# Value tiles of sample attention multiplied between the halves of a weight unit

**Profile.** How to read it: one execution, slowest core, us unless ns; L and a number is a source line. 1 busy time by engine, 2 the same in 40 slices (tenths; PEclk the granted TensorE clock), 3 DMA queues, 4 the chain that set the end, 5 groups by cost and what they waited for, 6 DMA issues and landing times.

```text
span 1557.4 us, 27023 instructions
## 1 busy us (share of the span) xinstructions
PE 1508.3 (97%) x11064; PEld 1422.2 (91%) x11064; DVE 821.5 (53%) x1054; ACT 571.4 (37%) x748; POOL 265.3 (17%) x370
## 2 busy tenths in 40 slices
PE   9999999899999999999999999999999999999995
PEld 9998777677777899999999999999999999999995
DVE  6668987674264767544444444444444433343434
ACT  6333333325554435333333333333333323232323
POOL 7976756420160000000000000000000000000101
PEclk9999999999999999999999999999999999999998
DMA  7545799989669444444444444444444444444442
GB/s 261 181 162 190 263 354 350 366 314 352 251 227 385 151 148 150 149 150 149 148 148 148 148 148 148 149 149 149 150 150 149 150 150 151 149 150 149 149 149 81
DMA packets 82130, 296.59 MB, mean 190 GB/s; under 512 B 9856, under 2 KB 10496, under 8 KB 81664
## 3 DMA queue, kind: packets, MB, share of 16 engines
q1 hardware_dynamic: 82048, 295.43, 56.2%
HBM read 289.31 MB, written 5.43 MB: 189 GB/s over the span
## 4 chain that ended last, share of the span: by engine, by line
PE 87%; DVE 7%; DMA 3%; ACT 2%; issue 1%; DVEq 0%; SPq 0%; ACTq 0%
PE ps L1777 20%; PE ps L1775 20%; PE ps L1776 20%; PE ps L1680 6%; PE ps L1682 5%; PE ps L1681 5%; DMA kv<-in_cv 3%; PE ps L1488 2%; PE ps L1514 2%; DVE wlo L864 1%; PE ps L1727 1%; PE ps L1726 1%; PE ps L1728 1%; DVE tm L915 1%; PE ps L1461 1%
## 5 line engine op out<-in xcount | busy, mean ns | idle before, releaser
L1124 DVE TENSOR_TENSOR wlo<-raw,whi 128x1024 fp32r<-128x1024 f32 x264 | 325.2, 1232 | 519.9 <-ACT whi L754 519.8
L754 ACT ACTIVATE whi<-raw 128x1024 fp32r<-128x1024 f32 x264 | 279.9, 1060 | 613.1 <-PE ps L1777 608.6
L1777 PE MATMUL ps<-xh,wlo 128*128 128x320 f32 x1400 | 432.6, 309 | 0.0
L1775 PE MATMUL ps<-xh,whi 128*128 128x320 f32 x1400 | 432.6, 309 | 0.0
L1776 PE MATMUL ps<-xl,whi 128*128 128x320 f32 x1400 | 432.6, 309 | 0.0
L1775 PEld LDWEIGHTS ps<-xh,whi 128*128 128x128 f32 x1400 | 262.8, 188 | 0.0
L1777 PEld LDWEIGHTS ps<-xh,wlo 128*128 128x128 f32 x1400 | 262.8, 188 | 0.0
L1776 PEld LDWEIGHTS ps<-xl,whi 128*128 128x128 f32 x1400 | 262.8, 188 | 0.0
L1680 PE MATMUL ps<-xh,whi 128*128 128x320 f32 x768 | 249.8, 325 | 10.6 <-DVE wlo L864 7.4
L1682 PE MATMUL ps<-xh,wlo 128*128 128x320 f32 x768 | 239.2, 311 | 0.0
L1681 PE MATMUL ps<-xl,whi 128*128 128x320 f32 x768 | 239.2, 311 | 0.0
(11 more groups left out here) (280 smaller groups left out, 1484.2 us busy)
## 6 DMA issues: line engine op xcount, KB each, us to landing
raw<-in_w_gu SPq DMA_DIRECT2D x176, 512.0 KB, 3.5
raw<-in_w_dn SPq DMA_DIRECT2D x88, 512.0 KB, 3.5
raw<-in_w_in SPq DMA_DIRECT2D x80, 512.0 KB, 5.1
kv<-in_ck SPq DMA_DIRECT2D x80, 512.0 KB, 7.6
kv<-in_cv SPq DMA_DIRECT2D x80, 512.0 KB, 7.4
raw<-in_w_out SPq DMA_DIRECT2D x32, 512.0 KB, 3.5
x<-in_xt SPq DMA_DIRECT2D x8, 320.0 KB, 8.1
out_kv<-z SPq DMA_DIRECT2D x2, 1280.0 KB, 9.8
```

What stands on the lines that cost most here:

```text
L754: act.activation(whi[:, j % SPL, :], raw[:, j % RAW, :], ACT.Copy).then_inc(S["w_hi"], 1)
L1124: v.tensor_tensor(wlo[:, j % SPL, :], raw[:, j % RAW, :], whi[:, j % SPL, :].bitcast(F32), ALU.subtract) \
L1775: t_.matmul(out, whi[:, slot, w], ah[:, k, :], start=(k == 0), stop=False)
L1777: last = t_.matmul(out, wlo[:, slot, w], ah[:, k, :], start=False, stop=(k == 2 * units - 1))
```

**Timings so far.**

| what | value |
|---|---|
| time before, median of 3 runs | 1554.68 us (1552.64 to 1554.78) |
| the profiled execution's own time | 1559.2 us |
| its span in the profile | 1557.4 us |
| TensorE (PE) busy | 1508.3 us, 97% |
| VectorE (DVE) busy | 821.5 us, 53% |
| ScalarE (ACT) busy | 571.4 us, 37% |
| HBM traffic over the span | 189 GB/s |

**Task.**

```
xn = rmsnorm(x, g_mix_norm)
z = xn @ w_in                      # 320 tokens x 2048 @ 2048 x 5120
q, k, v, u, h, gb, gc = split(z)
o_att = attend(q, k, v)            # prompt: 256 tokens; samples: 8 x 8 tokens over the cache
y_ssm = ssm_mixer(u); y_conv = gb * conv3(gc * h)
x = x + concat(norm(o_att), norm(y_ssm), norm(y_conv)) @ w_out
x = x + (silu(xn2 @ w_gate) * (xn2 @ w_up)) @ w_down
```

**Change tried.** The multiplications of value tiles move from the end of a unit to its middle, and the scores stay at the end. Each sample starts one slot earlier (36 instead of 37 for the first), its values begin 7 slots after its start instead of 6, and so stand in the same slots as before; its output is turned at step 12 instead of 11. The transposes of the first eight probability tiles come behind the scores of the slot, and fall in a slot that also has values in its middle. In the order of loads a slot's values stand ahead of its keys. Two slots with late work move (58 and 60 to 57 and 61), and the reloads of `x1` are issued one quarter at a time.

```diff
-LATE_SLOTS = (58, 60)
+LATE_SLOTS = (57, 61)
-START_OF = (37, 43, 49, 55, 61, 67, 73, 79)
+START_OF = (36, 42, 48, 54, 60, 66, 72, 78)
+TURN, VALUES, OUTPUT = 5, 7, 12
-SAMPLE_SLOT = START_OF[-1] + 12
+SAMPLE_SLOT = START_OF[-1] + OUTPUT + 1
...
         for s in range(SLOTS):
-            here = [("k", b, i, half) for i in range(KN) for b in batches(s, i) for half in range(2)]
-            here += [("v", b, j, 0) for b in range(DEC_BATCH) for j in range(KEY_TILES) if START_OF[b] + 6 + j // 2 == s]
+            here = [("v", b, j, 0) for b in range(DEC_BATCH) for j in range(KEY_TILES) if START_OF[b] + VALUES + j // 2 == s]
+            here += [("k", b, i, half) for i in range(KN) for b in batches(s, i) for half in range(2)]
...
                 if s == N_IN:
                     sy.wait_ge(S["m_ready"], NC)
                     sy.wait_ge(S["po_done"], 3)
-                    for c in range(2):
-                        sy.dma_start(x1[:, 4 * c:4 * c + 4, :], a["xt"][:, 4 * c:4 * c + 4, :]).then_inc(S[f"x_back{c}"], 16)
+                    load_x(0)
+                if s == N_IN + 2:
+                    load_x(1)
                 if s == PROMPT0 + 17:
                     sy.wait_ge(S["po_done"], NF)
                     sy.wait_ge(S["po_moved"], NF)
-                    for c in range(2, 4):
-                        sy.dma_start(x1[:, 4 * c:4 * c + 4, :], a["xt"][:, 4 * c:4 * c + 4, :]).then_inc(S[f"x_back{c}"], 16)
+                    load_x(2)
+                if s == PROMPT0 + 18:
+                    load_x(3)
...
 (TensorE, middle of the unit)
                 for r in prompt_pair(s, 0):
                     prompt_scores(r)
+                for j in range(0, KEY_TILES, 2):
+                    for b in batches(s, VALUES + j // 2):
+                        values(b, j)
+                        values(b, j + 1)
...
 (TensorE, end of the unit)
-                for b in batches(s, 11):
+                for b in batches(s, OUTPUT):
                     if b >= LATE:
                         turn_output(b)
-                for b in batches(s, 6):
+                for b in batches(s, TURN + 1):
                     turn_probabilities(b, 2)
-                for b in batches(s, 5):
-                    turn_probabilities(b, 0)
-                    turn_probabilities(b, 1)
                 for step in range(KN):
                     for b in batches(s, step):
                         scores(b, step)
-                for step in range(6, 11):
-                    for b in batches(s, step):
-                        values(b, 2 * step - 12)
-                        values(b, 2 * step - 11)
+                for b in batches(s, TURN):
+                    turn_probabilities(b, 0)
+                    turn_probabilities(b, 1)
                 for r in prompt_pair(s - 2, 0):
                     prompt_output(r)
                 for r in prompt_pair(s, 1):
                     turn_prompt(r)
```

More of the change, by code:

```diff
@@ L376, in fills @@
                 middle.append((5, ("sum", 2)))
-            for b in batches(s, 11):
+            for b in batches(s, OUTPUT):
                 if b >= LATE:
                     end.append((4, ("turn", b)))
-            for b in batches(s, 6):
+            for b in batches(s, TURN + 1):
                 end.append((7, ("pt", b, 2)))
-                end.append((4, ("av", b)))
-            for b in batches(s, 5):
-                end += [(6, ("pt", b, 0)), (7, ("pt", b, 1))]
-            for step in range(5):
+            for step in range(KN):
                 for b in batches(s, step):
                     end.append((6, ("score", b, step)))
+            for b in batches(s, VALUES):
+                middle.append((4, ("av", b)))
+            for b in batches(s, TURN):
+                end += [(6, ("pt", b, 0)), (7, ("pt", b, 1))]
             for r in prompt_pair(s - 2, 0):
@@ L410, in build @@
         KV_AT = {key: n for n, key in enumerate(KV_ORDER)}
-        TURNS = sorted(range(DEC_BATCH), key=lambda b: LATE_SLOTS[b] + 1.5 if b < LATE else START_OF[b] + 11)
+        TURNS = sorted(range(DEC_BATCH), key=lambda b: LATE_SLOTS[b] + 1.5 if b < LATE else START_OF[b] + OUTPUT)
         def released(key):
@@ L462, in load_kv, with load_x @@
                 sy.dma_start(kv[:, n % KV, :], src).then_inc(KV_IN[n % KV], 16)
+            def load_x(c):
+                sy.dma_start(x1[:, 4 * c:4 * c + 4, :], a["xt"][:, 4 * c:4 * c + 4, :]).then_inc(S[f"x_back{c}"], 16)
             def at_slot(s):
@@ L698, in _ @@
                     act.activation(sqa[:, 4 * c:4 * c + 4, 0:SEQ], z[:, ZQ + 4 * c:ZQ + 4 * c + 4, 0:SEQ], ACT.Square).then_inc(S["sq_ready"], 1)
-                for b in batches(s, 11):
+                for b in batches(s, OUTPUT):
                     if b >= LATE:
                         move_output(b)
-                for b in batches(s, 6):
+                for b in batches(s, TURN + 1):
                     probabilities(b, 2)
-                for b in batches(s, 5):
+                for b in batches(s, VALUES + 4):
+                    scale_output(b)
+                for b in batches(s, TURN):
                     probabilities(b, 0)
@@ L726, in _ @@
                     act.activation(ah[:, :, SEQ:NT], zg[:], ACT.Copy).then_inc(S["a_hi"], 1)
-                for b in batches(s, 10):
-                    scale_output(b)
                 for b in batches(s, -1):
```

**Effect.** Change in run time: +0.37%.

The changed kernel takes 1562.18 us (median of 6 runs, 1560.87 to 1563.06) where the kernel before takes 1554.73 us (median of 6 runs, 1552.64 to 1558.76): ratio 1.0037, 95% interval 1.0022 to 1.0052. It is slower by 3.4 to 8.1 us. The profiled execution after took 1563.06 us, with a span of 1561.3 us.

What follows compares the result with a forecast made beforehand. TensorE, busy 97% of the span, was taken to bound the kernel; 9.5 us of waits removed against 9 us added gave -0.5 us, with some 0.7 us for smoother traffic: 1553.5 us, range 1546 to 1560.

Steps and rivals of the forecast that it cites:

- 10.2 us gained: TensorE's waits: 9.5 us for value tiles and two banks taken off, and some 0.7 us for smoother traffic.
- 9 us added: TensorE's weight stream and prompt slots: 4 us for splits and 5 us for transposes waiting on score masks.
- the change was to save 3.0 us more: TensorE's two bank waits: the late value multiplication's 1.7 us and the prompt transpose's 1.3 us, both taken off whole.
- Waits for value tiles would go: TensorE's waits for value tiles from the cache, 7.5 us: 6.5 us go, as tile places return later.
- smoother traffic: Some 0.7 us gained for smoother traffic, beside the removed waits.
- The late work's wait: A late value multiplication's 1.7 us wait for a bank of transposed probabilities goes, as late slots move from the transposes.
- the prompt transposes' wait for a bank of sample probabilities: A transpose of prompt probabilities waits 1.3 us for a bank that sample probabilities held; all of it goes.
- Each split costs 0.22 us: Values alone between halves split the weight stream in about 22 slots, some 5 stretches vanish: 0.22 us times 18, 4 us.
- The transposes meet a bank still being masked: In eight prompt slots, with no values behind the scores, transposes wait 0.67 us each for the score mask, 5 us.
- The way in which the prediction said it would fail: VectorE reaches masks late, each of eight stalls doubles, projections wait, cache waits stay in part: 1561 us; slower had 0.30.

**Why the prediction was wrong.**

The prediction was 1553.5 us, no change, as the balance of 10.2 us gained (waits for value tiles and for two banks) and 9 us added (splits of the weight stream, waits for score masks). The kernel came to 1562.2 us, ratio 1.0037 (1.0022 to 1.0052), 3.4 to 8.1 us slower.

The main cause of the slower time is the new place of the value products: with them in the middle of the weight unit, nothing stands between the scores and the transposes of prompt probabilities, and the weight stream is broken once more in each slot that had no work in its middle. With all values put back to the end of the unit, behind the scores, keys loaded ahead of values again, and the rest of the change kept, the kernel took 1553.0 us, ratio 0.9984 (0.9974 to 0.9994). The place of the values, with the order of loads, therefore costs 8.2 us (5.4 to 11.0 when the intervals are combined). With the values put back from slot 67 on alone, where the attention of the prompt runs, it took 1555.1 us, ratio 0.9996: 6.4 of these 8.2 us lie there.

But this is about what the prediction added for it, 9 us. The step that failed is the other side of the balance: it put what the earlier starts themselves cost at nothing. The rest of the change was to gain 10.2 us; with the values back at the end it gained 2.5 us (0.9 to 4.0), and only 1.4 us of waits for value tiles had come back in that profile. So some 6 us are missing (10.2 less 2.5 and 1.4). The profiles show them as work that the shifted schedule adds: with the values at the end, slots 36 to 90 take 375.1 us, where before without the waits for value tiles takes 371.0 us and the change was to save 3.0 us more. They also show where; no run moves the schedule alone, or takes these places away one by one.

Point by point:

- **Waits for value tiles would go, 6.5 us, and 0.7 us from smoother traffic.** The waits went: the profile after has none, where before has 5.4 and 7.5 us in two profiles. Before, with only a quarter of each value tile loaded, took 1547.9 us, ratio 0.9943: the loads of values cost 8.9 us (6.7 to 10.9), which bounds the gain from above. The split of the gain between the order of the loads and their spread over more slots is open; with keys ahead of values again 1.4 us of wait came back.
- **The late work's wait (1.7 us) and the prompt transposes' wait for a bank of sample probabilities (1.3 us) would go.** Both are gone from the profile after, and slot 60 falls from 8.04 to 6.28 us. But the slot of the second, 72, did not get shorter: in it TensorE waits 0.75 us for ScalarE to empty a bank of prompt output and 0.76 us for a mask instead, and it goes from 9.3 to 10.1 us.
- **Each split costs 0.22 us, 4 us in all.** Too low. The count was right: 22 slots have a new split and five stretches behind units are gone. But a slot without other work in its middle takes 5.91 us with its values there and 5.58 us with values behind the scores: 0.33 us, and 0.38 us in a prompt slot. The step took the way back into the weight stream from a row and assumed a like cost on the way in, and both are about so: 0.25 us back and 0.24 us in, where two weight products stand 0.15 us apart. It left out that scores and values, done one behind the other, overlap (1.87 us together, 1.00 us each alone). The Trainium skill, page TensorEngine Tiling (Array Packing), Key Properties, says that changing the tiling mode drains the engine. The trace agrees on the way in: products of 128 x 32 start 0.24 us behind the last weight product, transposes, which have the shape of the weights, 0.15 us behind it. On the way back it shows little of it: 0.25 us behind products of 128 x 32 and 0.23 us behind transposes.
- **The transposes meet a bank still being masked, eight times 0.67 us, 5 us.** Right for six slots, which lost the values behind their scores: they wait 0.65 to 0.79 us each, 4.3 us in all. With 17 splits (22 less 5) at 0.33 us this makes 9.9 us, an estimate from these rows, against 9 forecast and 8.2 timed. The other two of the eight slots, 72 and 78, never had values there; their waits, 0.76 and 5.1 us, come from the earlier start, which puts the first scores of a sample into them, and with all values at the end they are still 0.76 and 4.5 us. In slot 78 VectorE works at the norm of the state-space output and then at that of the prompt probabilities, in program order ahead of the mask. VectorE's timeline there, after:

```profile
449.04 2.15 DVE L839 RECIPROCAL rstd_s<-rtmp 128x320 f32<-128x320 f32 x1
...
452.83 2.38 DVE L977 SCALAR_TENSOR_TENSOR z<-z,vec,rstd_s 128x320 f32<-128x320 f32 x4
455.13 0.17 DVE L968 RECIPROCAL pmax<-pmax 128x4 f32<-128x4 f32 x1
455.33 1.62 DVE L972 TENSOR_SCALAR sp<-sp,pmax 128x128 f32<-128x128 f32 x4
456.88 0.41 DVE L905 CUSTOM_DVE_ANT_0 sall<-ps,mask 128x256 f32<-128x256 f32 x1
```

  and TensorE's:

```profile
451.25 1.07 PE L1496 MATMUL ps<-kv,qst 128*32 128x256 f32 x16 [0.31 <-ACT qst L597]
457.44 1.51 PE L1569 MATMUL ps<-ident,sp 128*128 128x128 f32 x6 [5.12 <-DVE smax L905]
```

  The scores are done at 452.3 and the mask begins at 456.88. Before, this slot already waited 3.0 us for the norm of the prompt probabilities and 0.9 us for an exponent; it went from 10.6 to 13.2 us. With the transposes of v and of the second head put ahead of the first head's, so that the mask has time, the waits for masks vanished in all eight slots and the kernel took 1558.0 us, ratio 1.0017 (1.0007 to 1.0027): they are worth about 3 us (0.3 to 5.9).
- **What the sum left out.** The shift adds at other places too, and all but one of these stay with the values at the end. Slots 42, 48, 54 and 66 take 0.6 us more each, as the last transposes of a sample and the first scores of the next now stand there. A projection stands 1.8 us for the mask of the scores that now end the slot before it (slot 43). The one is in slot 85, where values stand 1.15 us for the output of the sample before to leave their bank; with the values at the end this wait is gone, but slots 85 to 90 then take 31.9 us, where before takes 29.9 and after 30.8.

From slot 36 to slot 90 the kernel after needs 384.4 us, and before without the value waits 371.0 us. The 13.4 us between them are what the change adds, less what it saves apart from value loads; the prediction had 6.0 us there (9 added, 3 saved). These are single profiles, and two of the same kernel differ by 2.6 us. Of the 13.4 us, 9.8 lie in the even slots 68 to 82 without 72 (61.1 against 51.3 us), and 2.6 of these in slot 78 alone. The way in which the prediction said it would fail, with 1561 us, is near the measured time in part by luck: the eight waits for masks came to 10.2 us, twice the forecast, but through one long wait and not by doubling each; a projection waited too, but the waits for value tiles did not stay.

**What to carry to other kernels.**

Before work is moved out of a row of side work, ask what it was hiding: here value products of 1 us covered the way from the scores over VectorE's mask to the next use of the same bank, and no wait before the change showed it. A place where the engine breaks its main stream costs in each slot (0.33 us here), so moved work belongs into slots that are broken anyway: of the prompt slots that had work in their middle already, five lost 0.13 to 0.15 us by the move (67, 69, 73, 75 and 81) and two gained as much (71 and 77); slot 74, with 0.39 us beside its wait, is an exception that is not explained. A schedule that shifts by one slot also puts new work side by side, and these meetings belong into the sum; here they took some 6 us of a gain of 10.2 us, by the estimate above. And a wait that hangs on another engine is not sized from one slot: look for the slots in which that engine has a long chain in front.

**What the runs showed of the hardware.**

The clock of TensorE does not answer the same way to the same wait. In slot 60 of both profiles of the kernel before, TensorE waits 1.69 us for a bank, and runs at the full clock ahead of it. The weight products behind it, in one profile and then in the other (stretch: us, PE busy (instructions), granted clock as a share, DMA share, GB/s):

```profile
311.86:315.20 3.34, 3.34 (x16) 0.50 0.58 193
```

```profile
314.23:317.50 3.27, 3.27 (x26) 1.00 0.53 200
```

In the first the clock is at half, 1.2 of 2.4 GHz, and slot 61 takes 7.63 us; in the second it stays full, and the slot takes 6.10 us. The like is seen in slots 11 and 12, which no kernel here changes: they take 9.8 to 13.4 us over the eight profiles, behind a like wait of 2.5 to 3.3 us for a weight unit. The Trainium skill, page TensorE: Matmul & The Clock Gate, Part 1, says that the chip's look at the engine's activity runs free of the kernel, so that the slow stretch varies from run to run. The two profiles agree with that, but do not show the reason. A wait saved can therefore be worth, beside its own length, nearly as much again in some executions: here 1.5 us behind 1.7 us in one of the two.
